# Transposing attention probabilities of both heads of a query tile together, at every second tick

## The chip, the core and the metric

The kernel runs on one core of a Trainium2 chip. The metric is the device time of one execution in microseconds. Before the change it is 724.22 us, the median of three runs (724.14 to 724.73).

A core has engines that run side by side, each with a queue of its own that is worked off in order: TensorE (PE in the profile; its weight loads are PEld), VectorE (DVE), ScalarE (ACT), GpSimd (POOL) and SyncE (SP), which here only issues loads. They wait for one another through semaphores: `wait_ge(s, n)` holds the engine's queue until semaphore `s` has reached `n`, and everything behind it in that queue is held too.

## The reference, cut to what matters

One decoder layer over 512 tokens of width 1024:

```
h = RMSNorm(x);  proj = h @ w_in          # split into parts for A (attention), B (recurrence), C (attention)
per head of A and C, for a tile of 128 queries:
    s = q @ k.T * scale + bias;  p = softmax(s);  o = p @ v
x += concat(A, B, C) @ w_out
x += MLP(conv3(RMSNorm(x) @ w_up)) @ w_down
x += sigmoid(RMSNorm(x) @ w_pg) * (p_in @ w_pe);  out = RMSNorm(x)
```

There are 12 attention heads of 64 columns (6 pairs) and 4 tiles of 128 queries. The product `p @ v` needs the keys on the partitions, while the softmax leaves the queries there, so each 128x128 block of probabilities is transposed on TensorE first.

## The kernel before, in words

**Units and slots.** All large products are cut into units: one unit is 8 blocks `k` of 3 matmuls of 512 columns (`products`, L584 to L586; each f32 factor is split into a high and a low part, `w_hi` and `w_lo`). ScalarE writes `w_hi` from the loaded weights (`split_hi`, L1026), VectorE then writes `w_lo` (`split_lo`, L1416). Units 0 to 29 are the input projection, units 30 to 37 are `w_out`. The order of all other work is written out by hand: "slot u" is the stretch in which TensorE computes unit u, and the other engines' queues have their part of slot u (`beside_unit`): they take the result of unit u-1 (`take`), split the weights of unit u+2, and do their share of the attention (`mixers`).

**Ticks.** The attention has 48 steps n: 8 for each pair of heads, two heads by turns (n even, n odd) for each query tile, and tiles from the longest (512 keys) down to the shortest (128 keys). `tile_of(n) + 1` is the number of 128-key blocks. Ticks m = 0 to 51 are placed four to a slot, in slots 19 to 31, behind blocks k = 1, 3, 5, 7 (slot 29: 4, 5, 6, 7; slot 30: 1, 3, 4, 6; slot 31: 0, 1, 2, 3). At tick m TensorE (`tick`) transposes the probabilities of step m-4 (`step_turn`, L728), at every eighth tick multiplies the transposed probabilities of a pair with its values (`values_of_pair`, L745), and computes the scores of step m (`step_score`, L714 and L716).

**A step's way.** Scores (PE) into one of two banks `score`; bias and row minimum (DVE, `step_logits`, L1643); exponential (ACT, `step_exp`, L1161); reciprocal (DVE, `step_invert`, L1649); normalising (POOL, L1972); transposes (PE, L728) into `turned[n % 2]`; copy to `probs_t` (ACT, `step_keep`, L1169). ScalarE's queue has, for tick m, `step_keep(m-4)`, then `step_exp(m)`.

**Values.** The units of kind "v" (`V_UNITS`: 10, 11, 14, 17, 20, 23, 26, 29) give the values, which are transposed too. In slot u+1, behind block k = 2 (`values_place`), TensorE runs `turn_values` (L700) into `turned[0]`, the bank that the even steps' transposes also use; VectorE copies them out (`keep_values`, L1632). Only slots 21, 24, 27 and 30 have both ticks and such values: there the first tick is behind k = 1, the values behind k = 2, the second tick behind k = 3. In VectorE's queue of slots 21, 24 and 27 the order is: take unit u-1, `step_logits` of the first tick, `step_invert`, `split_lo(slot + 2)`, `keep_values`. In slot 30 `split_lo` stands ahead of all of these.

An even step's transposes may not overwrite values that are still to be copied. So `step_turn` of an even step waits for `v_ready`, the count of copied values, up to those that were transposed before its tick. `turn_values` in turn waits for `probs_t_ready`, the copies of the steps that were transposed before it. So that this doesn't come late, ScalarE does the first `step_keep` of such a slot ahead of its `split_hi` (`keeps_first`).

Of the kernel before, what the change touches and what calls it, by code (L numbers as in the profile page):

```python
# [88 lines left out]
PROJ = len(UNITS)  # L89
# [34 lines left out]
TURN_LAG, VALUE_LAG = 4, 5  # L124
# [8 lines left out]
V_UNITS = [g[2] for g in GROUPS if g[0] == "v"]  # L133
# [13 lines left out]
def rounds_in(slot):  # L147
    return [n for _, batch in batches_in(slot) for n in batch]
# [9 lines left out]
STEPS = HEADS * TT  # L158

TICKS = STEPS + TURN_LAG  # L160
TICK_SLOTS = range(B_OUT_SLOT + 2, B_OUT_SLOT + 2 + TICKS // TT)


def tick_places(slot):

    return {PROJ - 1: (4, 5, 6, 7), PROJ: (1, 3, 4, 6), PROJ + 1: (0, 1, 2, 3)}.get(slot, (1, 3, 5, 7))
# [7 lines left out]
def values_place(slot):  # L174

    return 2


def ticks_in(slot):
    return [TT * TICK_SLOTS.index(slot) + i for i in range(TT)] if slot in TICK_SLOTS else []  # L180


def ticks_before_values(slot):

    here = sum(k <= values_place(slot) for k in tick_places(slot)) if slot in TICK_SLOTS else 0
    return TT * sum(s < slot for s in TICK_SLOTS) + here


def keeps_first(slot):

    return slot in TICK_SLOTS[1:] and slot < PROJ and slot - 1 in V_UNITS


def split_late(slot):
# [29 lines left out]
def tile_of(n):  # L224

    return TT - 1 - n % (2 * TT) // 2


def turned_at(n):

    n %= TURNED
    return sum((tile_of(m) + 1) * P for m in range(n))
# [38 lines left out]
def build(nc, a, out):  # L271
    bias_dram = nc.dram_tensor("bias_table", [HEADS, TABLE], F32, kind="Internal").ap()
    with ExitStack() as ctx:
# [3 lines left out]
        def sem(name):  # L277
            return ctx.enter_context(nc.semaphore(name))
# [132 lines left out]
        v_turned, v_ready = sem("v_turned"), sem("v_ready")  # L411
# [37 lines left out]
        def wait_taken(eng, group, rnd=0):  # L449

            kind, index, _ = GROUPS[group]
            if kind == "x":
                eng.wait_ge(x_ready, index - KT + 1)
            else:
                eng.wait_ge(acc_taken, rnd * UP_ROUND + sum(g[0] != "x" for g in GROUPS[:group + 1]))
# [60 lines left out]
        def values_before_tick(m):  # L516

            return sum(ticks_before_values(u + 1) <= m for u in V_UNITS)
# [57 lines left out]
        def _(pe):  # L576
# [114 lines left out]
            def turn_values(unit):  # L691
                g = V_UNITS.index(unit)
                wait_taken(pe, GROUP_OF[unit])
                steps_turned = ticks_before_values(unit + 1) - TURN_LAG
                if steps_turned > 0:
                    pe.wait_ge(probs_t_ready, min(steps_turned, STEPS))
                if g:
                    pe.wait_ge(v_ready, g)
                for t in range(TT):
                    mm = pe.transpose(turned[0][:, t * P:(t + 1) * P], v_t[:, t * P:(t + 1) * P], ident)  # L700
                mm.then_inc(v_turned, 1)
# [17 lines left out]
            def step_turn(n):  # L719
                pe.wait_ge(normed, n + 1)  # L720
                if n >= 2:
                    pe.wait_ge(probs_t_ready, n - 1)
                else:
                    pe.wait_ge(b_var, 2)
                if n % 2 == 0:
                    pe.wait_ge(v_ready, values_before_tick(n + TURN_LAG))
                for b in range(tile_of(n) + 1):
                    mm = pe.transpose(turned[n % 2][:, b * P:(b + 1) * P], probs[:, n % PROBS, b * P:(b + 1) * P], flip)  # L728
                mm.then_inc(probs_turned, 1)
# [18 lines left out]
                mm.then_inc(weighted, 1)  # L748

            def tick(m):  # L750
                if 0 <= m - TURN_LAG < STEPS:
                    step_turn(m - TURN_LAG)
                if m >= VALUE_LAG and (m - VALUE_LAG) % (2 * TT) == 2 * TT - 1:
                    values_of_pair((m - VALUE_LAG) // (2 * TT))
                if m < STEPS:
                    step_score(m)
# [213 lines left out]
            for n in range(PIECES):  # L970
                c, t = n // TT, n % TT
                u = PE_UNITS + c
# [38 lines left out]
        def _(act):  # L1011
# [129 lines left out]
            def b_square(pair):  # L1141
                act.wait_ge(b_out, pair + 1)
                act.activation(b_f[:, pair, SEQ:2 * SEQ], outs[pair][:, :], ACT.Square).then_inc(b_squared, 1)
# [20 lines left out]
            def step_keep(n):  # L1164
                keys = (tile_of(n) + 1) * P
                act.wait_ge(probs_turned, n + 1)
                if n >= TURNED:
                    act.wait_ge(weighted, n // TURNED)
                act.activation(probs_t[:, turned_at(n):turned_at(n) + keys], turned[n % 2][:, 0:keys], ACT.Copy).then_inc(probs_t_ready, 1)  # L1169
# [5 lines left out]
            def mixers(slot):  # L1175

                if rounds_in(slot):
                    split_piece(slot, 0)
                    split_piece(slot, 1)
                for n in rounds_in(slot):  # L1180
                    if n // 2 == HALF_LEVEL:
                        spread_chunks(n % 2)
                if slot == B_OUT_SLOT:
                    act.wait_ge(b_summed_state, 1)
                    act.activation(b_state[:, :, :].rearrange("p h c -> p (h c)"), score[0][:, 0:B_HEADS * HEAD], ACT.Copy)\
                       .then_inc(b_state_kept, 1)
                    b_square(0)
                    b_square(1)
                    act.wait_ge(table_out, 16)
                    load_bias(0)  # L1190
                    load_bias(1)
                for i, m in enumerate(ticks_in(slot)):
                    if m % (2 * TT) == 0 and 2 * TT <= m < (PAIRS - 1) * 2 * TT:
                        act.wait_ge(logits, m)
                        load_bias(m // (2 * TT) + 1)
                    if 0 <= m - TURN_LAG < STEPS and not (i == 0 and keeps_first(slot)):
                        step_keep(m - TURN_LAG)
                    if m < STEPS:
                        step_exp(m)
                    if slot < PROJ - 1:  # L1200
                        split_piece(slot, i)
                if B_OUT_SLOT <= slot < PROJ - 1:
                    for n in range(len(ticks_in(slot)), 2):
                        split_piece(slot, n)
                if slot == B_OUT_SLOT + 1:
                    b_rstd_of(0)
                    b_rstd_of(1)
# [54 lines left out]
            def beside_unit(u):  # L1262

                beside = u == PROJ + 1
                kind = GROUPS[GROUP_OF[u - 1]][0] if u - 1 in GROUP_OF else None
                if beside:
                    mixers(u)
                if kind == "x":
                    take(GROUP_OF[u - 1])
                if u == UP + 1:  # L1270
                    act.wait_ge(sumsq_ready, KT)
                    act.activation(sum_parts[:, 0, :], sumsq[:, :], ACT.Copy).then_inc(sum_hi_ready, 1)
                    root(1)
                    act.preload_act_table(ACT.Silu)
                if u == PROJ - 1:
                    for n in range(2):
                        split_piece(u, n)
                if keeps_first(u):
                    step_keep(ticks_in(u)[0] - TURN_LAG)
                if split_at(u) is not None and u + 2 < PG:  # L1280
                    split_hi(split_at(u))
                if u == PE_UNITS:
                    act.preload_act_table_set("natural_log_exp_and_others")
                if 2 <= u < 2 + B_HEADS:
                    key_of(u - 2)
                    forget_of(u - 2)
                if kind not in (None, "x"):
                    take(GROUP_OF[u - 1])
                if u == ROUND_SLOT + 2:
                    act.preload_act_table_set("natural_log_exp_and_others")  # L1290
                if u == 5:
                    act.wait_ge(conv_turned, 1)
                    act.activation(conv_cols[:, :, :], banks[4][:, 0:8 * FT].rearrange("p (c b) -> p c b", c=4),
                                   ACT.Copy).then_inc(conv_ready, 1)
                if u == 8:
                    act.wait_ge(table_ready, 2)
                    act.dma_start(bias_dram, table[:, :]).then_inc(table_out, 16)
                if u <= PROJ and not beside:
                    mixers(u)
                if u == DOWN + 10:  # L1300
                    act.wait_ge(p_turned, 1)
                    for c in range(2):
                        act.activation(p_hi[:, c, :], turned[c][:, :], ACT.Copy).then_inc(p_hi_ready, 1)
# [704 lines left out]
```

## Time and profile before

| | |
|---|---|
| time of a run, median of 3 | 724.22 us (724.14 to 724.73) |
| profiled execution: span from first to last instruction | 723.0 us |
| what lies around the span (the median less the span) | 1.2 us |
| TensorE busy | 713.9 us, 99% |
| mean granted TensorE clock | 0.998 of full speed |
| VectorE, ScalarE, GpSimd busy | 444.1, 314.1, 132.6 us |
| attention's ticks | from 147 to 258 us of the span |

The profiled execution has its span as its own time; the runs' times hold 1.2 us more. Starts are counted from the start of the span. A matmul's row has its start and a modelled end; matmuls of the same engine overlap in the rows, so their cost is read from one start to the next.

### The profile page before, as it was taken

The page shows a single profiled execution, that of the slowest core. Times are in us where ns is not written, and L with a number is a line of the kernel's source. Part 1 is how long each engine was busy: PE and PEld are TensorE (multiplying, and loading weights), DVE is VectorE, ACT ScalarE, POOL GpSimd, SP SyncE. Part 2 cuts the span into 40 slices and gives each one's busy share as a digit, 9 for nine tenths or more (in the row PEclk, how much of TensorE's full clock was granted, in tenths as well). Part 3 has the DMA queues.
Part 4 walks back from the last instruction along what each step waited for, and adds up shares of the span by engine and source line. Part 5 has one row for each costly group of instructions (what it writes and reads, how often), then busy time and mean ns, then how long its engine had stood idle before and what let it go on. Part 6 is the DMA issues. An engine that isn't in the chain of part 4 may idle for free.

```text
span 723.0 us, 10532 instructions
## 1 busy us (share of the span) xinstructions
PE 713.9 (99%) x3931; PEld 590.1 (82%) x3931; DVE 444.1 (61%) x722; ACT 314.1 (43%) x512; POOL 132.6 (18%) x104
## 2 busy tenths in 40 slices
PE   9999999999999999999999999999999999999995
PEld 7778888888888888888888888888888888888885
DVE  4775678497766736577667667667663243334536
ACT  5792223366566634543334334334332222125834
POOL 1015232045565412110110110110110000000000
PEclk9999999999999999999999999999999999999999
DMA  8433222322222113243332332332316323333202
GB/s 272 122 97 105 60 66 77 121 58 90 87 88 89 58 31 116 87 117 88 99 105 87 94 109 87 91 111 87 93 45 189 110 80 110 97 92 115 90 0 117
DMA packets 117425, 69.44 MB, mean 96 GB/s; under 512 B 2818, under 2 KB 112466, under 8 KB 117386
## 3 DMA queue, kind: packets, MB, share of 16 engines
q1 hardware_dynamic: 115374, 65.39, 30.5%
q10 hardware_dynamic: 2012, 3.52, 1.5%
q8 instruction: 26, 0.43, 0.2%
q14 instruction: 13, 0.11, 0.0%
HBM read 66.77 MB, written 2.13 MB: 95 GB/s over the span
## 4 chain that ended last, share of the span: by engine, by line
PE 98%; DVE 1%; issue 0%; ACT 0%; DVEq 0%; ACTq 0%
PE bank L584 27%; PE bank L586 26%; PE bank L585 26%; PE bank L956 2%; PE bank L954 2%; PE bank L955 2%; PE bank L629 2%; PE bank L745 2%; PE bank L728 2%; PE bank L714 1%; PE bank L716 1%; PE bank L799 1%; PE bank L788 1%; PE bank L700 0%; PE bank L966 0%; PE bank L672 0%
## 5 line engine op out<-in xcount | busy, mean ns | idle before, releaser
L584 PE MATMUL bank<-h_hi,w_hi 128*128 128x512 f32 x582 | 230.6, 396 | 0.0
L586 PE MATMUL bank<-h_hi,w_lo 128*128 128x512 f32 x582 | 227.1, 390 | 0.0
L585 PE MATMUL bank<-h_lo,w_hi 128*128 128x512 f32 x582 | 226.8, 390 | 0.0
L1026 ACT ACTIVATE w_hi<-raw 128x1024 fp32r<-128x1024 f32 (+1 forms) x104 | 108.0, 1040 | 259.5 <-PE bank L586 251.2
L1416 DVE TENSOR_TENSOR w_lo<-raw,w_hi 128x1024 fp32r<-128x1024 f32 (+1 forms) x104 | 127.7, 1228 | 90.1 <-ACT w_hi L1026 89.9
L586 PEld LDWEIGHTS bank<-h_hi,w_lo 128*128 128x128 f32 x582 | 109.2, 188 | 23.4
L584 PEld LDWEIGHTS bank<-h_hi,w_hi 128*128 128x128 f32 x582 | 109.3, 188 | 22.6 <-issue 1.1
L585 PEld LDWEIGHTS bank<-h_lo,w_hi 128*128 128x128 f32 x582 | 109.4, 188 | 21.0 <-issue 0.2
L1972 POOL TENSOR_SCALAR probs<-probs,row_inv 128x512 f32<-128x512 f32 (+3 forms) x48 | 62.5, 1308 | 72.1 <-DVE row_inv L1649 71.9
L584 PE MATMUL bank<-act_hi,w_hi 128*128 128x512 f32 x176 | 68.6, 389 | 0.0
L586 PE MATMUL bank<-act_hi,w_lo 128*128 128x512 f32 x176 | 68.5, 389 | 0.0
L585 PE MATMUL bank<-act_lo,w_hi 128*128 128x512 f32 x176 | 68.5, 389 | 0.0
L1982 POOL TENSOR_TENSOR conv_v<-conv_g,conv_v 128x512 f32<-128x512 f32 x22 | 28.3, 1287 | 212.9 <-DVE conv_v L1545 212.9
L1476 DVE TENSOR_TENSOR scratch<-bank,r_row 128x512 f32<-128x512 f32 x54 | 37.2, 690 | 43.9 <-PE bank L586 43.4
L585 PEld LDWEIGHTS bank<-act_lo,w_hi 128*128 128x128 f32 x176 | 33.0, 188 | 6.9
L586 PEld LDWEIGHTS bank<-act_hi,w_lo 128*128 128x128 f32 x176 | 33.0, 188 | 6.9
L584 PEld LDWEIGHTS bank<-act_hi,w_hi 128*128 128x128 f32 x176 | 33.0, 188 | 6.8
L1161 ACT ACTIVATE probs<-probs,row_min 128x512 f32<-128x512 f32 (+3 forms) x48 | 27.0, 562 | 24.3 <-DVE row_min L1643 23.9
L1643 DVE CUSTOM_DVE_ANT_0 probs<-bank,bias 128x512 f32<-128x512 f32 (+3 forms) x48 | 23.2, 486 | 21.3 <-PE bank L716 20.1
L1031 ACT ACTIVATE h_hi<-x_t,vec_cols 128x512 fp32r<-128x512 f32 x16 | 11.6, 724 | 51.6 <-DVE x_t L1511 51.6
L1169 ACT ACTIVATE probs_t<-bank 128x512 f32<-128x512 f32 (+3 forms) x48 | 20.7, 431 | 16.2 <-PE bank L745 9.6
L510 POOL TENSOR_TENSOR b_kq<-b_kq,b_tot 128x1024 f32<-128x1024 f32 (+1 forms) x7 | 15.5, 2214 | 33.8 <-PE bank L629 25.4
(259 smaller groups left out, 959.7 us busy)
## 6 DMA issues: line engine op xcount, KB each, us to landing
raw<-in_w_up SPq DMA_DIRECT2D x44, 512.0 KB, 3.6
raw<-in_w_in SPq DMA_DIRECT2D x26, 512.0 KB, 3.7
raw<-in_w_down SPq DMA_DIRECT2D x16, 512.0 KB, 3.4
raw<-in_w_out SPq DMA_DIRECT2D x8, 512.0 KB, 3.4
raw<-in_w_pg SPq DMA_DIRECT2D x8, 512.0 KB, 3.8
bias<-bias_table ACTq DMA_DIRECT2D x6, 512.0 KB, 3.7
raw<-in_w_down SPq DMA_DIRECT2D x8, 384.0 KB, 3.1
x_rows<-in_x SPq DMA_DIRECT2D x4, 512.0 KB, 5.2
```

What stands on the lines that cost most here:

```text
L510: ins = eng.tensor_tensor(both, both, total, ALU.mult)
L584: pe.matmul(bank, hi, x_hi, start=first, stop=False)
L585: pe.matmul(bank, hi, x_lo, start=False, stop=False)
L586: return pe.matmul(bank, lo, x_hi, start=False, stop=last)
L1026: act.activation(w_hi[:, u % SPLIT, 0:nk * ncol], raw[:, u % RAW, 0:nk * ncol], ACT.Copy)\
L1161: act.activation(probs[:, n % PROBS, 0:keys], probs[:, n % PROBS, 0:keys], ACT.Exp, scale=-1.0, bias=row_min[:, n:n + 1], accum_out=row_su ...
L1169: act.activation(probs_t[:, turned_at(n):turned_at(n) + keys], turned[n % 2][:, 0:keys], ACT.Copy).then_inc(probs_t_ready, 1)
L1416: dve.tensor_tensor(w_lo[:, u % SPLIT, 0:nk * ncol], raw[:, u % RAW, 0:nk * ncol], w_hi[:, u % SPLIT, 0:nk * ncol].bitcast(F32), ALU.subtr ...
L1476: return dve.tensor_tensor(out, bank, r_row[:, :], ALU.mult)
L1643: dve.tensor_tensor_reduce(out=probs[:, n % PROBS, 0:keys], in0=score[n % 2][:, 0:keys], in1=bias[:, pair % 2, head % 2, SEQ - keys:SEQ], ...
L1972: pool.tensor_scalar(probs[:, n % PROBS, 0:keys], probs[:, n % PROBS, 0:keys], row_inv[:, n:n + 1], None, ALU.mult)\
L1982: pool.tensor_tensor(conv_v[:, j % 3, :], conv_g[:, j % 3, :], conv_v[:, j % 3, :], ALU.mult).then_inc(prod_ready, 1)
```

## The change

The transposes of two steps now stand together. At an odd tick m TensorE transposes steps m-5 and m-4 (both heads of one query tile), at an even tick none. The odd steps keep their tick, the even steps come one tick later. ScalarE's copies follow the same order: at an odd tick `step_keep(m-5)`, `step_keep(m-4)`, then `step_exp(m)`. The early copy ahead of `split_hi` (`keeps_first`) is gone. The counts in the two waits follow: `turn_values` waits for the copies of the steps transposed at the odd ticks before it, and an even step's transposes wait for the values that were transposed before tick n+5 rather than n+4. VectorE's and GpSimd's queues are not touched.

```diff
-def keeps_first(slot):
-
-    return slot in TICK_SLOTS[1:] and slot < PROJ and slot - 1 in V_UNITS
+def turns_at(m):
+
+    return [n for n in (m - TURN_LAG - 1, m - TURN_LAG) if m % 2 and 0 <= n < STEPS]
+
+
+def turned_before(m):
+
+    return max(m - m % 2 - TURN_LAG, 0)
...
                 wait_taken(pe, GROUP_OF[unit])
-                steps_turned = ticks_before_values(unit + 1) - TURN_LAG
+                steps_turned = turned_before(ticks_before_values(unit + 1))
                 if steps_turned > 0:
...
                 if n % 2 == 0:
-                    pe.wait_ge(v_ready, values_before_tick(n + TURN_LAG))
+                    pe.wait_ge(v_ready, values_before_tick(n + TURN_LAG + 1))
...
             def tick(m):
-                if 0 <= m - TURN_LAG < STEPS:
-                    step_turn(m - TURN_LAG)
+                for n in turns_at(m):
+                    step_turn(n)
...
-                    if 0 <= m - TURN_LAG < STEPS and not (i == 0 and keeps_first(slot)):
-                        step_keep(m - TURN_LAG)
+                    for n in turns_at(m):
+                        step_keep(n)
                     if m < STEPS:
                         step_exp(m)
...
-                if keeps_first(u):
-                    step_keep(ticks_in(u)[0] - TURN_LAG)
```

## Rows read from the trace of the kernel before

**Rows 1.** The page: busy time of each engine, and the granted clock by slices.

```profile
PE 713.9 (99%) x3931; PEld 590.1 (82%) x3931; DVE 444.1 (61%) x722; ACT 314.1 (43%) x512; POOL 132.6 (18%) x104
...
PEclk9999999999999999999999999999999999999999
```

**Rows 2.** Waits of TensorE: line, releaser, total us, times, longest.

```profile
PE bank L788 <- DVE q_both L1410: 1.5, 1, 1.5
```

**Rows 3.** Timeline (start us, duration us, instruction), TensorE at ticks 0 and 9.

```profile
147.32 0.39 PE L714 MATMUL bank<-k_both,q_both 128*128 128x512 f32 x1
...
147.77 0.39 PE L584 MATMUL bank<-h_hi,w_hi 128*128 128x512 f32 x1
...
165.18 0.38 PE L728 MATMUL bank<-square,probs 128*128 128x128 f32 x2
...
165.87 0.39 PE L584 MATMUL bank<-h_hi,w_hi 128*128 128x512 f32 x1
```

**Rows 4.** Timeline: the transposes of tick 45, one step of four blocks.

```profile
250.16 0.60 PE L728 MATMUL bank<-square,probs 128*128 128x128 f32 x4
```

**Rows 5.** Timeline of slot 21: ScalarE, GpSimd and VectorE up to the values' copy.

```profile
163.56 0.36 ACT L1169 ACTIVATE probs_t<-bank 128x256 f32<-128x256 f32 x1
...
163.82 1.05 ACT L1026 ACTIVATE w_hi<-raw 128x1024 fp32r<-128x1024 f32 x1
...
164.56 0.60 POOL L1972 TENSOR_SCALAR probs<-probs,row_inv 128x128 f32<-128x128 f32 x1 [0.67 <-DVE row_inv L1649]
...
164.90 1.23 DVE L1416 TENSOR_TENSOR w_lo<-raw,w_hi 128x1024 fp32r<-128x1024 f32 x1 [0.44 <-ACT w_hi L1026]
...
166.04 0.68 DVE L1632 COPY v_tok<-bank 128x512 f32<-128x512 f32 x1
```

**Rows 6.** Timeline of slot 24, ticks 20 and 21.

```profile
192.80 1.05 ACT L1026 ACTIVATE w_hi<-raw 128x1024 fp32r<-128x1024 f32 x1
...
193.02 0.16 DVE L1649 RECIPROCAL row_inv<-row_sum 128x1 f32<-128x1 f32 x1
...
193.88 1.23 DVE L1416 TENSOR_TENSOR w_lo<-raw,w_hi 128x1024 fp32r<-128x1024 f32 x1 [0.70 <-ACT w_hi L1026]
...
194.30 0.60 PE L728 MATMUL bank<-square,probs 128*128 128x128 f32 x4
...
195.02 0.68 DVE L1632 COPY v_tok<-bank 128x512 f32<-128x512 f32 x1
```

**Rows 7.** Timeline of slot 27, ticks 32 and 33.

```profile
220.12 0.16 DVE L1649 RECIPROCAL row_inv<-row_sum 128x1 f32<-128x1 f32 x1
...
220.31 1.23 DVE L1416 TENSOR_TENSOR w_lo<-raw,w_hi 128x1024 fp32r<-128x1024 f32 x1
220.38 1.63 POOL L1972 TENSOR_SCALAR probs<-probs,row_inv 128x128 f32<-128x128 f32 x1 [1.50 <-DVE row_inv L1649]
...
221.03 0.38 PE L728 MATMUL bank<-square,probs 128*128 128x128 f32 x2
...
221.45 0.68 DVE L1632 COPY v_tok<-bank 128x512 f32<-128x512 f32 x1
```

**Rows 8.** Timeline of slot 30: the values' copy, with what ended the wait before it.

```profile
249.67 0.69 DVE L1632 COPY v_tok<-bank 128x512 f32<-128x512 f32 x1 [0.63 <-PE bank L700]
```

**Rows 9.** Timeline of tick 4, the first with transposes.

```profile
154.34 0.39 PE L586 MATMUL bank<-h_hi,w_lo 128*128 128x512 f32 x1
...
154.74 0.08 DVE L1643 DVE_READ_ACCUMULATOR2_ANT row_min<- 128x1 f32 x1
...
155.03 0.36 PE L714 MATMUL bank<-k_both,q_both 128*128 128x256 f32 x1
```

**Rows 10.** Timeline of slot 29, ticks 41 to 43.

```profile
242.75 0.36 ACT L1169 ACTIVATE probs_t<-bank 128x256 f32<-128x256 f32 x1
...
243.01 0.71 ACT L1161 ACTIVATE probs<-probs,row_min 128x512 f32<-128x512 f32 x1
...
243.28 0.27 PE L728 MATMUL bank<-square,probs 128*128 128x128 f32 x1
```

**Rows 11.** Timeline of TensorE's first matmuls.

```profile
1.46 3.78 PE L788 MATMUL bank<-q_both 128*128 128x512 f32 x8 [1.46 <-DVE q_both L1410]
```

## The prediction

> **What bounds the kernel now.** I read the page first: TensorE is busy 713.9 of 723.0 us and its granted clock stands at its upper level in every slice [rows 1]. The list of waits then shows that TensorE waits for another engine only once for any length, 1.5 us at the very start, and never in the attention [rows 2]. So the time is the length of TensorE's queue. A change can win only what it takes out of that queue, and each wait it puts into it is paid in full, since no later idle time could absorb it. The question is therefore narrow: does the queue's own work get shorter, and does each of its waits still find its semaphore reached? For the second part I read timelines around the moved instructions, in the four slots in which values are transposed between two ticks (21, 24, 27, 30), and around the ends of the attention.
>
> **TensorE's own work.** The number of transposes stays 120, the scores stay. What could be saved is what it costs to go from products to transposes and back: 24 groups instead of 48. Tick 0 has 512-key scores and no transposes: from its first score matmul to the next product are 0.45 us. Tick 9 has the same scores behind two transposes: from the first transpose to the next product are 0.69 us [rows 3]. So two transposes with their group cost 0.24. Tick 9's two transposes span 0.38 us, four span 0.60 [rows 3, 4], so from one to the next are (0.60 - 0.38)/2 = 0.11 us, two are 0.22. The group as such costs 0.24 - 0.22 = 0.02 us. Putting two groups together saves at most 24 x 0.02 = 0.5 us if all were like this one. The even ticks of 256 and 128 keys without transposes aren't in the trace: with short score matmuls next to each other their weight loads may come out of cover, where a transpose ahead of them hid it now. I bound the whole between -2.9 (24 x 0.12, if half of what two transposes cost were the group's and went) and +0.5 (the 0.02 with the other sign), and take +0.1, near the row.
>
> **The wait that gets tight.** Values are transposed into `turned[0]` behind block 2, and the next even step's transposes wait for their copy. Before, the tick behind block 3 had an odd step (the other bank); the even step was at block 5, some 2 us later. Now the even step m-5 leads the tick behind block 3: one block, 3 x 0.23 us (half of the 0.45 of tick 0's two score matmuls), is all that lies between. Everything behind it in TensorE's queue waits along: its partner's transposes, the scores, the products. The copy alone takes 0.68 us, and in VectorE's queue it stands behind `split_lo` of the unit two ahead, 1.23 us, which needs ScalarE's `split_hi`, 1.05 us. The diff shortens this chain at one place: ScalarE no longer puts a copy of probabilities ahead of `split_hi`. Slot by slot, with before's starts shifted:
>
> - Slot 21 [rows 3, 5]. TensorE reaches the transposes of tick 9 at 165.18 - 0.24 (tick 8 has none) = 164.94. ScalarE can begin `w_hi` at 163.56 instead of 163.82, 0.26 sooner; `w_lo` moves from 164.90 to 164.64, the copy from 166.04 to 165.78, and it ends at 166.46. With 0.04 for the semaphore the transposes start at 166.50. Stall: 1.56 us.
> - Slot 24 [rows 6]. Tick 20 loses four transposes, 4 x 0.11 = 0.44. TensorE arrives at 194.30 - 0.44 = 193.86. `w_hi` was held at 192.80 by the early copy, which itself waited for the pair's values product; without it, it is done long before. VectorE is then held only by the scores of tick 20: its reciprocal moves from 193.02 to 192.58, `w_lo` starts 0.07 later (ended 193.88), the copy 1.14 later (195.02 - 193.88), at 193.79, and ends at 194.47. Transposes at 194.50. Stall: 0.64 us.
> - Slot 27 [rows 7]. Arrival 221.03 - 0.24 = 220.79. Reciprocal at 219.88, `w_lo` at 219.95, copy from 221.09 to 221.77, transposes at 221.80. Stall: 1.01 us.
> - Slot 30 [rows 4, 8]. `split_lo` is ahead already, and the copy waits only for the transposed values. These move from 249.67 to 249.23 with the 0.44 of tick 44; copy done at 249.91, transposes at 249.95 against an arrival of 250.16 - 0.44 = 249.72. Stall: 0.23 us.
>
> Sum: 3.44 us. Of it the 0.26 in slot 21 and the whole of ScalarE's early start are already taken off; without them it would be more.
>
> Bounds for these terms: below, each could be 0 if VectorE's `w_lo` came after the copy, which the unchanged queue excludes in three slots; so below 2.4 (the three at three quarters) needs an error in my starts of 0.3 us each. Above see the port below.
>
> **Smaller places.** Tick 4: TensorE gets there at 154.34 + 0.23 = 154.57, now with no transposes before the scores, but these wait for the row minimum of step 2, which ends at 154.74 + 0.08 = 154.82 [rows 9]. The scores start at about 154.85 instead of 155.03, a gain of 0.18 for 0.44 of transposes that come back at tick 5: +0.26 us. Slot 29: the odd step of tick 43 needs the copy of step 37. ScalarE has that copy at 242.75, with the next instruction at 243.01; now two copies stand there, 0.26 apart, the second ends near 243.37, and TensorE wants it at 243.28 [rows 10]: +0.1 us, bounds 0 and 0.4. In the other slots copies come one place later in ScalarE's queue, behind an exponential that comes sooner; its exponentials of odd steps are not late, because the odd step's scores still have to pass VectorE (0.68) while the second copy (0.36 to 0.60) runs. The last product with the values needs copies of steps 46 and 47 together; 0.26 us more on ScalarE lies beside a block of 0.69: 0, at most 0.2. No DMA is moved: the bias loads stand at the same ticks, before the copies, and SP's queue waits for `w_lo`, which comes sooner. POOL's normalising is not moved; each odd step is wanted at the same time as before, each even one later.
>
> **Sum.** 3.44 (four waits) + 0.26 + 0.1 + 0.1 (own work) = 3.9 us on the span, 723.0 to 726.9. With the 1.2 us around it, as before: 728.1 us, against a median of 724.22.
>
> **A rule of the skill, weighed.** In slot 27 GpSimd's normalising of 128 keys starts 0.07 behind `w_lo` and takes 1.63 us, while the one of the same size in slot 21 took 0.60; `w_lo` took 1.23 in both, though in slot 21 it started within GpSimd's instruction [rows 5, 7]. The Trainium skill, page "SBUF — State Buffer", section "Who interferes with whom", says that a VectorE instruction with two SBUF inputs and a GpSimd one that reads SBUF exclude each other, and the second to issue blocks fully. By that rule `w_lo` of slot 21, moved to 164.64, would wait for GpSimd until 165.16, and the sum would be 4.4; the row of slot 27 agrees with it, the row of slot 21 doesn't show it.
>
> **The rivals.**
>
> 1. *The copies are in time (no change).* For it: ScalarE's earlier `w_hi`, by up to some 1 us in slot 24. Against: the copy ends before TensorE arrives only if `w_lo` starts 1.6 us sooner in slot 21 and 1.0 in slot 27, where ScalarE's previous exponential or the tick's own scores hold the chain. Then +0.46 remains: 724.7.
> 2. *Faster: the groups cost more than the 0.02.* The place is each passage from products into transposes and back. Price: up to 0.12 a group, 24 groups, -2.9, and the odd ticks without it. It decides against the waits once a group costs over 3.8/24 = 0.16 us, or once the waits fall below a third and a group costs 0.07; with waits at 1.2: 724.22 - 2.9 + 1.2 + 0.4 = 722.9. Against it is the 0.24 for two transposes in tick 9, which leaves nearly nothing for the group.
> 3. *The chain is longer than shifted rows say.* `w_lo` beside GpSimd's normalising: in slot 21 `w_lo` could start 0.52 later, when GpSimd is done [rows 5], and one more of the three could be slowed by 0.3 to 0.5. Sum +0.9: 729.0.
> 4. *The clock falls in a gap.* Three new gaps of 0.6 to 1.6 us. At the start, behind 1.46 us without a matmul, eight 512-column matmuls took 3.78 us, 0.47 each, twice the 0.23 of later [rows 3, 11], though the granted clock is shown at full there. If each gap cost as much as that stretch, half of 3.78, it would be 3 x 1.9 = 5.7 more: 733.8. The Trainium skill, page "TensorE: Matmul & The Clock Gate", Part 1, has idle time gate the clock to its half rate. Against it: the products of these slots continue right behind, and the opening was without any work before.
>
> **How the numbers follow.** Forecast (four waits, together 2.4 to 4): 0.72, 728.1, own range 726.8 to 729.0. Rival 3: 0.10. Rival 4: 0.02. Rival 1: 0.10. Rival 2: 0.06. A measurement of this kernel tells 0.2%, 1.4 us, from no change. Faster is rival 2, 0.05 (the rest of it falls within 0.2%); within 0.2% is rival 1 and that rest, 0.11; slower is the rest, 0.84. The range holds the forecast and rival 3 with some room below for waits that are half of what I work out: 725.6 to 729.8.
>
> **What would show it.** In the profile after: TensorE's waits have VectorE's copy into `v_tok` (L1632 before) as releaser, three or four times, the longest 1.5 us, in slot 21; gaps in that order 21, 27, 24, 30. `w_hi` of slots 21, 24 and 27 start sooner, by 0.26, some 2 and 0.4 us. The 24 groups show pitches of 0.11 within. If instead tick 9 starts at about 165.0 without a gap, the step on the chain of `split_lo` and copy is wrong; if the ticks got shorter by over 0.1 us a pair, the step on the group's cost is.

## The result

| | before | after |
|---|---|---|
| median of 5 runs | 724.17 us (724.03 to 724.73) | 729.01 us (728.87 to 729.08) |
| span of the profiled execution | 723.0 us | 727.1 us |
| TensorE busy | 713.9 us | 715.0 us |

The ratio is 1.0064, with a 95% interval of 1.0053 to 1.0075: slower, by 4.8 us. The same kernel run again, beside the experiments below, had 728.68 us against 724.55 us of before, 4.1 us more (ratio 1.0056, 1.0041 to 1.0072). The spans of the two profiles differ by 4.1 us too. The forecast was 3.9 us more, and a time of 728.1 us.

TensorE's list of waits in the kernel after (line, releaser, total us, times, longest), which answers to [rows 2]:

```profile
PE bank L733 <- DVE v_tok L1635: 2.7, 3, 1.2
PE bank L793 <- DVE q_both L1413: 1.5, 1, 1.5
PE bank L733 <- POOL probs L1975: 0.2, 1, 0.2
```

L733 is the line of the transposes (L728 before), L1635 the copy of the values (L1632 before). The wait at the start is as it was. New are three waits of the transposes for the copy. The last line is the wait in slot 30. The list names GpSimd, whose instruction ended at about that time, but that one normalises step 43, which isn't waited for here; steps 40 and 41 had been normalised over 4 us before. It is the copy again, as the timeline below shows.

The timeline of slot 21 after (start us, duration us, instruction), which answers to [rows 3, 5]:

```profile
163.51 1.05 ACT L1031 ACTIVATE w_hi<-raw 128x1024 fp32r<-128x1024 f32 x1
...
164.55 1.66 POOL L1975 TENSOR_SCALAR probs<-probs,row_inv 128x128 f32<-128x128 f32 x1 [0.69 <-DVE row_inv L1652]
164.59 1.23 DVE L1419 TENSOR_TENSOR w_lo<-raw,w_hi 128x1024 fp32r<-128x1024 f32 x1
...
164.97 0.40 PE L591 MATMUL bank<-h_hi,w_lo 128*128 128x512 f32 x1
...
165.74 0.68 DVE L1635 COPY v_tok<-bank 128x512 f32<-128x512 f32 x1
...
166.57 0.63 PE L733 MATMUL bank<-square,probs 128*128 128x128 f32 x4 [1.20 <-DVE v_tok L1635]
```

The chain stands there as it was worked out: `w_hi` at 163.51 (163.56 forecast), `w_lo` at 164.59 (164.64), the copy at 165.74 (165.78). The transposes start 0.15 us after the copy's end at 166.42. The idle time in brackets is counted from the modelled end of the last product (164.97 + 0.40); counted from start to start, 166.57 - 164.97 = 1.60, the gap is 1.37 us above the usual 0.23 of a product. Below, gaps are counted from start to start, since the list leaves out the short ones.

The other three slots after, which answer to [rows 6], [rows 7] and [rows 4, 8]:

```profile
195.41 0.68 DVE L1635 COPY v_tok<-bank 128x512 f32<-128x512 f32 x1
...
196.24 0.95 PE L733 MATMUL bank<-square,probs 128*128 128x128 f32 x7 [0.58 <-DVE v_tok L1635]
...
223.52 0.68 DVE L1635 COPY v_tok<-bank 128x512 f32<-128x512 f32 x1
...
224.35 0.63 PE L733 MATMUL bank<-square,probs 128*128 128x128 f32 x4 [0.95 <-DVE v_tok L1635]
...
253.03 0.69 DVE L1635 COPY v_tok<-bank 128x512 f32<-128x512 f32 x1 [0.63 <-PE bank L705]
...
253.87 0.96 PE L733 MATMUL bank<-square,probs 128*128 128x128 f32 x7 [0.17 <-POOL probs L1975]
```

In each, the transposes start 0.15 us behind the copy's end: 196.09 and 196.24, 224.20 and 224.35, 253.72 and 253.87. From start to start the gaps above 0.23 are 0.75, 1.12 and 0.34 us. (The rows with x7 hold seven of the group's eight transposes.)

Tick 4 after, which answers to [rows 9], and the joined transposes of tick 5:

```profile
154.32 0.39 PE L591 MATMUL bank<-h_hi,w_lo 128*128 128x512 f32 x1
154.83 0.39 PE L719 MATMUL bank<-k_both,q_both 128*128 128x256 f32 x1
...
156.56 1.03 PE L733 MATMUL bank<-square,probs 128*128 128x128 f32 x8
```

The scores of tick 4 start 0.51 us behind the last product, 0.28 more than usual. The kernel before lost 0.1 us at this tick too, in two gaps too short for the list: its transposes started 0.28 us behind the last product (154.62 and 154.34), and the second 0.16 behind the first. Over ticks 4 and 5 together the kernel after is 0.27 us longer. Eight transposes span 1.03 us: (1.03 - 0.27)/7 = 0.11 from one to the next, as in groups of four.

### The profile page after: what moved, and what is told of

It is laid out like the page before. It is cut to its first block, busy times and chain, and to the rows that moved or that the text cites. A ratio compares the mean times of both kernels' runs of the same rounds, so it can differ in the third digit from the quotient of the medians.

```text
span 727.1 us, 10532 instructions
## 1 busy us (share of the span) xinstructions
PE 715.0 (98%) x3931; PEld 590.5 (81%) x3931; DVE 444.0 (61%) x722; ACT 312.7 (43%) x512; POOL 134.7 (19%) x104
## 4 chain that ended last, share of the span: by engine, by line
PE 95%; DVE 3%; ACT 1%; issue 1%; POOL 0%; ACTq 0%; DVEq 0%
PE bank L589 26%; PE bank L590 25%; PE bank L591 25%; PE bank L959 2%; PE bank L961 2%; PE bank L960 2%; PE bank L634 2%; PE bank L733 2%; PE bank L750 2%; PE bank L719 1%; PE bank L721 1%; PE bank L804 1%; DVE w_lo L1419 1%; PE bank L793 1%; PE bank L971 0%
## 5 line engine op out<-in xcount | busy, mean ns | idle before, releaser
L1975 POOL TENSOR_SCALAR probs<-probs,row_inv 128x512 f32<-128x512 f32 (+3 forms) x48 | 64.5, 1348 | 74.2 <-DVE row_inv L1652 74.1
L1174 ACT ACTIVATE probs_t<-bank 128x512 f32<-128x512 f32 (+3 forms) x48 | 18.2, 432 | 13.5 <-PE bank L733 13.5
```

What stands on the lines that cost most here:

```text
L1975: pool.tensor_scalar(probs[:, n % PROBS, 0:keys], probs[:, n % PROBS, 0:keys], row_inv[:, n:n + 1], None, ALU.mult)\
```

## The experiments

Each was run beside the kernel before on the same chip; differences of medians are to that. It had 724.72 us beside the first four (the copy first, the other bank, the two halves), 724.54 us beside the next four (both mends, the smaller places, more groups, the early copy) and 724.55 us beside the last three (the smaller places mended, the kernel after again, the change with its waits taken out). None leaves out a part of the computation.

The medians hold something that has nothing to do with the change. In the thirteen profiles the first score product of tick 0 starts anywhere from 146.27 to 147.35 us, though the instructions ahead of it are the same in all. The stretch of the attention is much steadier, from that start to the first large product behind the last product with values: 147.32 to 260.57, so 113.25 us, in the kernel before; 147.27 to 264.73, so 117.46, in the kernel after; and 117.49 in its repetition. The table has both measures:

| | groups joined | median over before, us | stretch over before, us |
|---|---|---|---|
| the kernel after | 24 | 4.8 | 4.2 |
| the kernel after again | 24 | 4.1 | 4.2 |
| the copy first | 24 | 1.6 | 2.0 |
| the other bank | 24 | 2.5 | 3.0 |
| both mends together | 24 | 0.8 | 0.7 |
| all but the four slots with values | 20 | 0.1 | 0.6 |
| only the four slots with values | 4 | 4.0 | 4.1 |
| the smaller places single too | 18 | 1.1 | 1.2 |
| that mended | 17 | 0.1 | 0.0 |
| more groups | none, 33 cut | 0.6 | 0.6 |
| without the early copy | none | 0.7 | 1.0 |
| the change with its waits taken out | 21 | 0.1 | 0.4 |

**The copy first.**

```diff
+                    if values_at == i + 1:
+                        keep_values(slot - 1)
                     if i == (slot == TICK_SLOTS[0]) and split_late(slot):
                         split_lo(slot + 2)
...
-                    if values_at == i + 1:
-                        keep_values(slot - 1)
```

> The kernel after, with one edit on VectorE: the copy of the values stands ahead of split_lo in slots 21, 24 and 27, as it does in slot 30. Theory (the loss is TensorE's wait for this copy, and most of it is the split_lo ahead of the copy): each of the three waits, 1.39, 0.78 and 1.15 us in the trace of after, shrinks to about slot 30's 0.37, so 2.2 us less: 726.8. Rival (the groups of up to eight transposes, or a cost that has nothing to do with the copy): 729.0, no change.

Measured: 726.35 us, +1.6 (ratio 1.0023, 1.0013 to 1.0032). Its timeline in slot 21:

```profile
164.18 0.69 DVE L1635 COPY v_tok<-bank 128x512 f32<-128x512 f32 x1 [0.26 <-PE bank L705]
...
164.79 1.22 DVE L1419 TENSOR_TENSOR w_lo<-raw,w_hi 128x1024 fp32r<-128x1024 f32 x1
165.02 0.63 PE L733 MATMUL bank<-square,probs 128*128 128x128 f32 x4 [0.18 <-DVE v_tok L1635]
```

VectorE now waits for the transposed values (0.26 us idle) and copies them at once. All four gaps are the same, 0.34 to 0.35 us from start to start, so the three longer ones lost 2.2 us together: over half of the loss was the `split_lo` in front of the copy. The rest of each wait is the copy itself, 0.69 us and 0.15 for the restart against one block of products.

**The other bank.**

```diff
+        def values_bank(unit):
+            return turned[1 if unit + 1 in TICK_SLOTS else 0]
...
-                if n % 2 == 0:
-                    pe.wait_ge(v_ready, values_before_tick(n + TURN_LAG + 1))
+                if n == 0:
+                    pe.wait_ge(v_ready, values_before_tick(n + TURN_LAG + 1))
+                if n % 2 == 1:
+                    pe.wait_ge(v_ready, values_before_tick(n + TURN_LAG))
```

(`turn_values` and `keep_values` use `values_bank(unit)`.)

> The kernel after, with the values of slots 21, 24, 27 and 30 transposed into turned[1], the bank of the odd steps; the wait for the copy moves from the even step's transposes to the odd step's, which follow them. Theory (the wait is real work's order and not the price of a group): each wait shrinks by the even step's transposes that now run under it, 2 x 0.11 in slots 21 and 27, 4 x 0.11 in 24 and 30, to 1.17, 0.34, 0.93 and 0: 1.25 us less, 727.8, and TensorE's gaps stand in the middle of the groups. Rival (gap for another reason, say ScalarE's copies of probabilities): the gaps stay ahead of the groups, 729.0.

Measured: 727.25 us, +2.5 (ratio 1.0037, 1.0023 to 1.0052). Its timeline in slot 21:

```profile
165.14 0.38 PE L739 MATMUL bank<-square,probs 128*128 128x128 f32 x2
...
165.69 0.68 DVE L1641 COPY v_tok<-bank 128x512 f32<-128x512 f32 x1
...
166.52 0.41 PE L739 MATMUL bank<-square,probs 128*128 128x128 f32 x2 [1.00 <-DVE v_tok L1641]
```

The gap moved into the middle of the group: the even step's two transposes run, and the odd step's wait. The copy itself is where it was. The gaps there are 1.16, 0.32 and 0.91 us in slots 21, 24 and 27, and there is none in slot 30; expected were 1.17, 0.34, 0.93 and 0. What holds TensorE is thus this bank's copy and nothing at the group's edge.

**The two halves of the change.** In both, a list `SINGLE` names the first ticks of the pairs that keep one step per tick; the early copy stays in slots that begin with such a pair. The first run has the list below, so 20 groups stay joined; the second has all other pairs in the list, so only these four are joined.

```diff
+SINGLE = (8, 20, 32, 44)
...
+    first = m - m % 2
+    steps = (m - TURN_LAG,) if first in SINGLE else (m - TURN_LAG - 1, m - TURN_LAG) if m % 2 else ()
```

> The kernel after, but in the four slots with values (ticks 8 and 9, 20 and 21, 32 and 33, 44 and 45) one step is transposed per tick as before, with the early copy on ScalarE; the other 20 groups stay joined. Theory (all but 0.5 us of the loss is in these four slots): 3.7 us less, 725.3, and no wait of TensorE for v_tok. Rival (the joined groups cost in general): 4/24 of the loss goes, 728.2.

Measured: 724.86 us, +0.1 (ratio 1.0003, 0.9994 to 1.0013). TensorE's list has no wait for `v_tok`. The smaller gaps are still there, 0.31 us ahead of the scores of tick 4 and 0.21 inside the transposes of tick 43, and the stretch of the attention is 0.6 us longer than before. The medians don't show it; their interval leaves room for it.

> The other half of the change alone: only the four groups in the slots with values are joined, the other 20 stay as before. Theory: all four waits are there, 3.7 us over before: 727.9. Rival (the joined groups cost in general): 4/24 of 4.8 over before, 725.0.

Measured: 728.74 us, +4.0 (ratio 1.0054, 1.0038 to 1.0071). Its waits of TensorE:

```profile
PE bank L748 <- DVE v_tok L1653: 3.1, 3, 1.6
```

Four groups carry 4.1 of the 4.2 us of the stretch, and the other twenty alone 0.6. The two add up to more than the whole, because the longest wait is 1.6 us here and 1.2 in the kernel after. Counted from tick 0, the kernel after comes 0.2 us later to the transposes of slot 21, as it waits for a row minimum at tick 4, and VectorE's queue sets the end of the wait all the same: the one loss is taken off the other. The other 0.15 is `w_lo`, which takes 1.37 us here instead of 1.23, beside GpSimd:

```profile
164.17 0.60 POOL L1993 TENSOR_SCALAR probs<-probs,row_inv 128x128 f32<-128x128 f32 x1 [0.66 <-DVE row_inv L1670]
...
164.24 1.37 DVE L1437 TENSOR_TENSOR w_lo<-raw,w_hi 128x1024 fp32r<-128x1024 f32 x1 [0.17 <-ACT w_hi L1046]
```

**Both mends together.**

> The kernel after with both edits: the copy of the values ahead of split_lo, and the values in the odd steps' bank. Each alone left waits of 0.34 to 0.37 us (copy first: four of them behind the group's start) or about 2.4 us in sum (other bank). Theory: together the 0.34 is covered in slots 24 and 30 by the even step's four transposes (0.44) and to 0.12 in slots 21 and 27 by its two (0.22): 0.25 us of waits are left, 3.4 less than after: 725.6. Rival (the two edits act on the same part of the wait and don't add): 726.3.

Measured: 725.33 us, +0.8 (ratio 1.0012, 1.0003 to 1.0022). TensorE's list has no wait for `v_tok` left, but the list leaves out short ones. Slot 21 still has one in the middle of its four transposes, which take 0.76 us instead of 0.60:

```profile
165.27 0.76 PE L739 MATMUL bank<-square,probs 128*128 128x128 f32 x4
```

It is 0.13 us from start to start, and 0.12 in slot 27, as expected (0.12 in both); each ends 0.15 us behind the end of the copy. Slots 24 and 30 have none. The rest are the two smaller places, 0.31 us at tick 4 and 0.18 at tick 43.

**The smaller places single too.** `SINGLE = (4, 8, 20, 32, 42, 44)`.

> The kernel after, with single steps again at ticks 8/9, 20/21, 32/33, 44/45 and also at 4/5 and 42/43, the two smaller places; 18 groups stay joined. Theory (4 waits plus 0.26 at tick 4 plus 0.1 to 0.2 in slot 29 are all the loss; a joined group by itself costs nothing): no difference from before that can be measured, within 0.3 us of it. Rival 2 of the prediction (joining groups saves up to 0.12 each): 2.1 us faster than before.

Measured: 725.62 us, +1.1 (ratio 1.0016, 1.0007 to 1.0025): a miss, both ways. Its timeline in slot 29:

```profile
241.16 0.72 ACT L1181 ACTIVATE probs<-probs,row_min 128x512 f32<-128x512 f32 x1 [2.57 <-DVE row_min L1664]
...
241.88 0.64 ACT L1189 ACTIVATE probs_t<-bank 128x256 f32<-128x256 f32 x2
...
242.34 0.30 PE L748 MATMUL bank<-square,probs 128*128 128x128 f32 x1 [0.94 <-issue]
```

I had made a new wait. With ticks 40 and 41 joined, ScalarE's copies of steps 36 and 37 stand behind the exponential of step 40, which waits for VectorE until 241.16. With tick 42 single, its transposes need the first of these copies; joined, they would have come a tick later. A pair of ticks can't be looked at without its neighbours, since a copy's place in ScalarE's queue is set by the pair before.

**That mended.** `SINGLE = (4, 8, 20, 32, 40, 42, 44)`.

> As the kernel with six tight tick pairs single, which got a new wait of 1.1 us at tick 42: there, tick 41 had two joined steps whose copies stand late in ScalarE's queue, and tick 42's single step needed the first of them. Here ticks 40 and 41 are single too; 17 groups stay joined. Theory (the waits are all the loss, a joined group costs nothing): that wait is gone and the time is within 0.3 us of before. If a joined group cost something, 17 of them would show.

Measured: 724.63 us, +0.1 (ratio 0.9998, 0.9989 to 1.0007). The only wait in TensorE's list is the 1.5 us at the start. With 17 groups joined, the time is that of before, and so is the stretch of the attention, 113.25 us in both profiles: joining gives nothing, and all of the loss is in the waits.

**More groups.** The kernel before, with a step's transposes cut in two around the scores.

```diff
+                halves = 0 <= n < STEPS and tile_of(n) >= 1 and m < STEPS
-                if 0 <= m - TURN_LAG < STEPS:
-                    step_turn(m - TURN_LAG)
+                if 0 <= n < STEPS:
+                    step_turn(n, 0 if halves else None)
...
                 if m < STEPS:
                     step_score(m)
+                if halves:
+                    step_turn(n, 1)
```

> The kernel before, with more passages instead of fewer: at each tick with scores, a step's transposes of two or more blocks are cut in two, the second half behind the scores (33 steps, so 33 groups more). Nothing is left out. Theory (a group by itself costs 0.02 us): 0.7 us more than before, 725.4. Rival 2 (a group costs up to 0.12): 4 us more, 728.7. Waits for other engines could add to either, which the list of waits will show.

Measured: 725.17 us, +0.6 (ratio 1.0009, 0.9999 to 1.0018). The number fits, but the trace gives the most of it another source. A tick with four transposes and 256-key scores takes 1.14 us from the last product before it to the second behind it, cut or not (1.135 to 1.143 before, without tick 4 and its gaps, and 1.139 to 1.145 here). What grew are two gaps of 0.20 us ahead of the values' transposes, in slots 24 and 30; together they are 0.4 of the 0.6 us by which the stretch is longer. So a passage costs not even 0.02, and 33 more of them under 0.2 us.

**The early copy.** The kernel before with `keeps_first` never true.

> The kernel before, with only the early copy on ScalarE taken away (keeps_first never true), steps single as before. This measures the other way to pay: turn_values then waits for a copy of probabilities that stands behind split_hi. From the rows of before: in slot 21 the copy moves from 163.92 to 164.9 against 164.03 wanted, 0.9 us; slot 24 nothing (its copy waits for the values product anyway); slot 27 0.1. Sum 1.0 over before: 725.7, with the wait at the transposes of the values. Rival (ScalarE's order has no effect, the early copy was idle care): as before.

Measured: 725.25 us, +0.7 (ratio 1.0010, 1.0001 to 1.0019). Its timeline in slot 21:

```profile
162.51 1.04 ACT L1026 ACTIVATE w_hi<-raw 128x1024 fp32r<-128x1024 f32 x1
...
163.46 0.36 ACT L1169 ACTIVATE probs_t<-bank 128x256 f32<-128x256 f32 x1
163.51 1.69 POOL L1972 TENSOR_SCALAR probs<-probs,row_inv 128x128 f32<-128x128 f32 x1 [0.67 <-DVE row_inv L1649]
163.59 1.23 DVE L1416 TENSOR_TENSOR w_lo<-raw,w_hi 128x1024 fp32r<-128x1024 f32 x1 [0.17 <-ACT w_hi L1026]
...
163.92 0.63 PE L700 MATMUL bank<-square,sumsq 128*128 128x128 f32 x4 [0.72 <-issue]
```

The transposes of the values wait until the copy behind `w_hi` has ended at 163.82: 0.89 us more from start to start, near the 0.9 expected. The stretch of the attention is 1.0 us longer, as expected, though the medians differ by 0.7. In the order with single steps the copy has to stand ahead of `split_hi`. In the joined order no step is transposed at that tick, so it can go; what it buys is a `w_hi` that is earlier, and that isn't enough.

**The kernel after again, and the change with its waits taken out.** The second has the values in the odd steps' bank, their copy ahead of `split_lo`, and `SINGLE = (4, 40, 42)`.

> The kernel after, unchanged, on the same chip as the two below, so that they can be compared with it directly. Expected: 4.8 us over before, as measured first.

Measured: 728.68 us, +4.1 (ratio 1.0056, 1.0041 to 1.0072), with the same waits as in the first profile.

> The change with its waits taken out where they arise: values in the odd steps' bank, their copy ahead of split_lo, and single steps only at ticks 4/5, 40/41 and 42/43; 21 of 24 groups joined, the four beside the values among them. Theory: no waits are left and grouping brings nothing, so within 0.3 us of before, and 4.8 less than after. If joining saved up to 0.12 a group, it would be 2.5 us faster than before.

Measured: 724.66 us, +0.1 (ratio 1.0003, 0.9994 to 1.0012). TensorE's list has no wait in the attention. 21 of 24 groups are joined, also the four beside the values, and the median is that of before. The waits aren't gone to the last, though: slots 21 and 27 keep 0.13 and 0.12 us in the middle of the group, as with both mends, and the transposes of the values in slot 21 lose another 0.14. The stretch of the attention is 0.4 us longer than before. The run that shows joining without waits is the one with 17 groups. No version was faster than before.

## Why the prediction was right

**The mechanism** is the one forecast, and the experiments separate it: with the copy ahead of `split_lo` the gaps fall to one size, in the other bank they move inside the group, and the half of the change with the four slots has nearly the whole loss (4.1 of 4.2 us of the stretch), the other half 0.6. The signs named beforehand came: the waits for the copy, in the order of slots 21, 27, 24, 30, and pitches of 0.11 within the groups. Only the longest is 1.37 us instead of 1.5. `w_hi` of slot 27 came 0.9 us sooner against TensorE's queue instead of 0.4, without effect, since `w_lo` stands behind VectorE's work on the scores of tick 32 there. And the prediction's "ended 193.88" in slot 24 names the start of `w_lo`; its sum uses it as the start and is right.

**The four waits**, 3.44 us forecast: 1.37 + 0.75 + 1.12 + 0.34 = 3.58 us from start to start, and 0.03 more in each for the first transpose behind the wait, which is followed after 0.14 us instead of 0.11; 3.7 in all. Slot by slot against 1.56, 0.64, 1.01 and 0.23, two terms were mis-sized and nearly cancelled, so that the sum is closer than its parts by luck:

- The restart. I allowed 0.04 us from the copy's end to the transposes; it is 0.15 in all four. That is the 0.11 by which slots 24, 27 and 30 are above their forecast. No row stood beside the 0.04. It isn't far off at tick 4, where the scores start 0.06 behind the row minimum (154.69 + 0.08 = 154.77, and 154.83). Why the copy takes longer to release TensorE stays open.
- The arrival in slot 21. I had 164.94; TensorE was there at 165.20 (164.97 + 0.23), because of the 0.27 us of ticks 4 and 5, while VectorE's chain ran at its own times (the copy ended 0.04 before its forecast). I had added this loss and the wait in slot 21 as if they were apart. The half with the four slots alone, without the loss at tick 4, has 0.2 us more of wait from the earlier arrival.

**The smaller places**: 0.27 us at ticks 4 and 5 against 0.26. In slot 29 the second transpose of tick 43 starts 0.32 us behind the first instead of 0.11: 0.2 against 0.1, inside its bounds. The products with the values and the last tick show no gap.

**TensorE's own work**, +0.1 us forecast. 3.7 + 0.27 + 0.2 = 4.2, which is the 4.2 us of the stretch and leaves nothing for it. The short even ticks that I feared for are no dearer: a pair of 128-key ticks, each counted from the last product before it to the second behind it, takes 0.682 + 1.344 = 2.03 us after and 2 x 1.017 = 2.03 before.

**What lies around the span** was wrong by 0.6. I took 1.2 us, the median less the profile's span. In the experiments each run has its own span, and the difference is 1.8 us (1.7 to 1.9 over all runs), as 724.58 and 722.8, 728.53 and 726.7, 724.83 and 723.0. So the profiled execution of before, at 723.0 us, belongs to a run near 724.8, as the slowest of the three was (724.73), and not to the median. This is why the first comparison of medians has 4.8 us where the profiles have 4.1, and most of why 729.01 lies above 728.1. A forecast from the profile's own time, 724.8, would have been 728.7.

**The rivals.** The copies in time (no change) and the faster case fell with the result: the 33 additional passages leave less than 0.01 for each, far below the 0.16 that would have decided. The clock did not fall in the gaps: it is granted in full from before the attention to its end, with a mean over the profile of 0.998 as before, and the products right behind the gap of slot 21 keep their 0.23. The longer chain by GpSimd's share didn't come in the kernel after: in slot 21 GpSimd's normalising did start first, by 0.04 us, and still `w_lo` took its usual 1.23 us and GpSimd paid, 1.66 us instead of 0.60. It isn't ruled out as a mechanism, only small: in the half with the four slots the same two instructions start 0.07 us apart, GpSimd keeps its 0.60, and `w_lo` takes 1.37, which costs 0.14 us and not the 0.52 that I had as the price.

The Trainium skill, page "SBUF — State Buffer", section "Who interferes with whom", has the second of the two to issue wait for the first. The row of slot 21 after agrees so far that GpSimd ends 1.06 us late beside a `w_lo` of 1.23; which of them issued first, the starts in the profile don't tell. For VectorE as the one that comes second the traces don't agree: `w_lo` lost 0.14 us where GpSimd still had 0.53 to go, and in slot 21 before it lost nothing, though it started 0.26 us before GpSimd's end [rows 5].

## What to carry to other kernels

Where one engine is busy 99% of the time, an edit that joins small pieces has to show what it takes out of that engine's queue. Here the price of a passage, read from two ticks that differ only in their transposes, was 0.02 us, and it said beforehand that there was little to win.

When a step is moved closer to another use of the same buffer, compare two times. One is what the waiting engine has to do between the two uses (here one block, 0.69 us). The other is everything that the emptying engine does until the buffer is free (here `split_lo` 1.2, copy 0.7, restart 0.15), and not the copy alone.

Two losses in front of the same chain are not added: who comes late once waits less at the next place.

Where the time ahead of the changed part varies from run to run, measure the changed part by itself in the profiles. Here that shows 0.4 to 0.6 us where medians show 0.1.

## What was not expected of the hardware

- From the end of VectorE's copy to the start of the waiting transposes on TensorE are 0.15 us, in all four slots after, and the second transpose follows the first after 0.14 us instead of 0.11. Groups that didn't wait have neither. Behind the row minimum of tick 4 it is 0.06.
- Passing from products to transposes and back is all but free: eight in a row have the pitch of four (0.11), and 33 more passages cost under 0.2 us together.
- GpSimd's normalising of 128 keys takes 0.60 us alone, and 1.66 beside VectorE's `w_lo` even when it starts 0.04 us before it; the `w_lo` keeps its 1.23. Who pays isn't told by who starts first in the profile: with starts 0.07 us apart it was VectorE in the half with the four slots (1.37 and 0.60), and with 0.08 GpSimd without the early copy (1.23 and 1.69). GpSimd pays nearly the whole of `w_lo`, VectorE 0.14 us.
